# Latent attention: scores from high and low parts in fp32r, and late values placed in the next round

### What does this kernel compute?

```python
q = (rms_norm(c_q, q_norm) @ w_q_up).reshape(b, s, 8, 96)      # 64 plain + 32 rotary
kv = (rms_norm(c_kv, kv_norm) @ w_kv_up).reshape(b, s, 8, 128) # 64 key + 64 value
...
sc = einsum("bqhd,bkhd->bhqk", qn, k_nope) + einsum("bqhd,bkd->bhqk", qr, k_rope)
p = softmax(where(causal, sc * 96 ** -0.5, -inf), axis=-1)
out = einsum("bhqk,bkhd->bqhd", p, v)
```

### Which lines change?

The raw queries are written in halves of 512 tokens, and GpSimd makes high and low parts of keys (in place, the high parts into four tiles of 4 KB) and of queries (in place, one buffer). Each score tile is three fp32r matmuls per 512 keys and the mask. Query and key groups are reordered at the start, and the weight splits on GpSimd are threaded between the new ones. The values of query tiles 4 to 7 are cut in two: key tiles 4 to 7 at the round's end, key tiles 0 to 3 beside tiles 0 to 3 of the next round.

```diff
-        QOP = at("QOP", 88, [P, 2, 2, S])
+        QRAW = at("QRAW", 88, [P, 2, S])
+        QL = at("QL", 88, [P, 2, S], F32R)
+        QH = at("QH", 96, [P, 2, S], F32R)
         KOP = at("KOP", 0, [P, MLA_HEADS, S])
+        KL = at("KL", 0, [P, MLA_HEADS, S], F32R)
+        KH = [[at("KH00", 80, [P, S], F32R), at("KH01", 84, [P, S], F32R)],
+              [at("KH10", 124, [P, S], F32R), at("KH11", 168, [P, S], F32R)]]
...
 # GpSimd
-            Groups("kv").ready(pool, 7)
+            def split_key(head):
+                hi, lo = KH[head // 2 % 2][head % 2], KL[:, head, :]
+                pool.tensor_tensor(hi[:, :], KOP[:, head, :], zero[:, :].to_broadcast([P, S]),
+                                   ALU.add).then_inc(krot_done, 1)
+                pool.wait_ge(krot_done, key_split(head) - 1)
+                pool.tensor_tensor(lo, KOP[:, head, :], hi[:, :].bitcast(F32),
+                                   ALU.subtract).then_inc(krot_done, 1)
+                pool.wait_ge(krot_done, key_split(head))
+            def split_queries(i):
+                for part in range(2):
+                    g, k = query_group(i, part)
+                    g.wait_free(pool, k)
+                    for hh in range(2):
+                        hi, lo, raw = (q[:, hh, halves(part)] for q in (QH, QL, QRAW))
+                        pool.tensor_tensor(hi, raw, zero[:, :].to_broadcast([P, HALF]),
+                                           ALU.add).then_inc(krot_done, 1)
+                        pool.wait_ge(krot_done, query_split(i, part, hh) - 1)
+                        pool.tensor_tensor(lo, raw, hi.bitcast(F32), ALU.subtract).then_inc(krot_done, 1)
+                        pool.wait_ge(krot_done, query_split(i, part, hh))
+            g, k = key_group(0)
+            g.wait_free(pool, k)
+            split_key(0)
+            split_key(1)
+            split_queries(0)
+            g, k = key_group(3)
+            g.ready(pool, k)
             for head in (MLA_HEADS - 2, MLA_HEADS - 1):
                 pool.tensor_copy(KOP[64:128, head, :], KR[64:128, :]).then_inc(krot_done, 1)
-            pool.wait_ge(krot_done, MLA_HEADS)
-            with pool.Fori(UNIT0["mla"] // 2 + 1, FFN_RAW // 2) as i:
+            pool.wait_ge(krot_done, EARLY_ROPE + 14)
+            split(UNIT0["mla"] // 2 + 1, 0, ahead=0)
+            for i in range(1, MLA_HEADS // 2):
+                g, k = key_group(i)
+                g.wait_free(pool, k)
+                split_key(2 * i)
+                split_key(2 * i + 1)
+                split_queries(i)
+                if i == 1:
+                    split(UNIT0["mla"] // 2 + 1, 1, ahead=0)
+            with pool.Fori(UNIT0["mla"] // 2 + 2, FFN_RAW // 2) as i:
...
 # TensorE
+            def scores(i, t, hh):
+                if t in (0, 4):
+                    pe.wait_ge(krot_done, query_split(i, t // 4, hh))
+                n = mla_group(i, t, hh)
+                g.before(pe, n)
+                tokens, key_hi = slice(t * P, (t + 1) * P), KH[i % 2][hh]
+                for h in range(t // 4 + 1):
+                    end = min((h + 1) * HALF, (t + 1) * P)
+                    out, at = g.psum(n)[:, h * HALF:end], slice(h * HALF, end)
+                    pe.matmul(out, QH[:, hh, tokens], key_hi[:, at], start=True, stop=False)
+                    pe.matmul(out, QH[:, hh, tokens], KL[:, 2 * i + hh, at], start=False, stop=False)
+                for h in range(t // 4 + 1):
+                    end = min((h + 1) * HALF, (t + 1) * P)
+                    m = pe.matmul(g.psum(n)[:, h * HALF:end], QL[:, hh, tokens], key_hi[:, h * HALF:end],
+                                  start=False, stop=end != (t + 1) * P)
...
+            for hh in range(2):
+                scores(0, 0, hh)
             for i in range(MLA_HEADS // 2):
                 for t in range(TT):
                     for hh in range(2):
                         if t + 1 < TT:
-                            scores(t + 1, hh)
+                            scores(i, t + 1, hh)
                     if t == TT - 1 and i < 3:
-                        for hh in range(2):
-                            queries(i + 1, hh)
+                        for part in range(2):
+                            queries(i + 1, part)
+                    if t < 4 and i:
+                        past_value(i - 1, t)
                     if t == 4:
-                        early_values(0)
-                    transposes(t, 0)
+                        early_value(i, 0)
+                    transposes(i, t, 0)
                     if 4 <= t < 7:
-                        early_values(t - 3)
-                    transposes(t, 1)
+                        early_value(i, t - 3)
+                    transposes(i, t, 1)
                 if i < 3:
-                    pe.wait_ge(krot_done, 2 * i + 4)
-                    for hh in range(2):
-                        scores(0, hh, i + 1)
-                late_values()
+                    scores(i + 1, 0, 0)
+                own_values(i)
+                if i == 3:
+                    for j in range(4):
+                        past_value(i, j)
+                if i < 3:
+                    scores(i + 1, 0, 1)
...
 # VectorE: the two norms of the state-space branch come after the last value copy
-                else:
-                    dve.wait_ge(tab_done, 2)
-                    ssd_normed(p - 2)
+            for k in range(2):
+                ssd_normed(k)
```

More of the change, by code:

```diff
@@ L594, in diff_neg, with query_group, key_group, token_group @@
             return t + 1 if t < 4 else 4 + 2 * (t - 4) + c + 1
+        def query_group(i, part):
+            return (Groups("mla"), MLA_GROUPS * i + part) if i else (Groups("kv"), 6 + part)
+        def key_group(p):
+            return (Groups("kv"), 2 * p) if p < 3 else (Groups("mla"), 1)
+        def token_group(p):
+            return (Groups("kv"), 2 * p + 1) if p < 3 else (Groups("mla"), 0)
+        EARLY_ROPE = MLA_HEADS - 2
+        def key_split(head):
+            pair, own = head // 2, head % 2 + 1
+            return EARLY_ROPE + 2 * own if pair == 0 else MLA_HEADS + 12 * pair + 2 * own
+        def query_split(i, part, hh):
+            n = 4 * part + 2 * hh + 2
+            return EARLY_ROPE + 4 + n if i == 0 else MLA_HEADS + 12 * i + 4 + n
         def mla_group(i, t, hh):
@@ L1187, in _, with keys @@
             wait_split("kv")
-            g = Groups("kv")
             slot = unit("mla", 0, q=1)
-            def keys(p, k):
+            def keys(p):
+                g, k = key_group(p)
                 g.before(pe, k)
@@ L1194, in keys, with token_values @@
                         w_used[1] if p == 0 else w_used[0] if p == 3 else None).then_inc(g_ready, 1)
-            def token_values(p, k):
+            def token_values(p):
+                g, k = token_group(p)
                 g.before(pe, k)
@@ L1204, in token_values @@
                 m.then_inc(g_ready, 1)
-            for p in range(3):
[L1207 to L1210, removed]
-            g = Groups("mla")
[L1214 to L1221, removed]
@@ L1223, in _, with queries @@
-            wait_split("q")
+            def queries(i, part):
+                own, cut = unit("mla", 1 + i // 2, q=i % 2), halves(part)
+                g, k = query_group(i, part)
+                g.before(pe, k)
+                for hh in range(2):
+                    out = g.psum(k)[:, halves(hh)]
+                    for b in range(2):
+                        n = 4 * (i % 2) + 2 * hh + b
+                        w = slice(n * P, (n + 1) * P)
+                        m = pe.matmul(out, WH[:, own, w], QNH[:, b, cut], start=b == 0, stop=False)
+                        if part == hh == b == 0:
+                            m.then_inc(w_used[1 - i % 2], 1)
+                        pe.matmul(out, WH[:, own, w], QNL[:, b, cut], start=False, stop=False)
+                        m = pe.matmul(out, WL[:, own, w], QNH[:, b, cut], start=False, stop=b == 1)
+                m.then_inc(g_ready, 1)
@@ new lines, in _ @@
+            for p in range(3):
+                keys(p)
+                token_values(p)
+            wait_split("q")
+            for part in range(2):
+                queries(0, part)
+            token_values(3)
+            keys(3)
+            g = Groups("mla")
+            def scores(i, t, hh):
[13 more added lines that the diff above has]
+                                  start=False, stop=end != (t + 1) * P)
+                if i == 3 and t == 0:
+                    m.then_inc(w_used[1 - hh], 1)
+                pe.matmul(g.psum(n)[:, tokens], identb[:, :], aheadb[:, :],
+                          start=False, stop=True).then_inc(g_ready, 1)
@@ new lines, in transposes @@
+            def transposes(i, t, hh):
+                primed(pe, m_prob, i * (2 * TT) + (2 * t + hh + 1))
+                for q in range(t // 4 + 1):
+                    n = mla_bank(t, hh, q)
+                    if n >= 2:
```

(73 more changed lines are left out.)

### What does the profiler show before the change?

The page is one execution under the profiler, slowest core; times in us unless marked ns, Lnnn a source line. Parts: engine busy times, 40 slices in busy tenths (PEclk is TensorE's granted clock), DMA queues, the critical chain, the costliest instruction groups (busy, mean ns, idle before and its releaser), DMA issues.

```text
span 2249.0 us, 27860 instructions
## 1 busy us (share of the span) xinstructions
PE 2174.2 (97%) x9634; PEld 1681.4 (75%) x9634; DVE 1286.1 (57%) x1335; ACT 847.3 (38%) x1352; POOL 1143.7 (51%) x842
## 2 busy tenths in 40 slices
PE   7999999999999999999999999999999999999998
PEld 5777765567688888888887676777777777888787
DVE  6864365536786556555558877666576456311223
ACT  4343255543343333333334354455434424100112
POOL 3533510167666676666668753223245562544475
PEclk9999999999999999999999999999999999999999
DMA  5111000033311111111114320000011111111153
GB/s 205 57 34 42 29 20 10 10 131 122 103 48 56 56 56 56 56 54 48 47 51 155 131 70 29 28 28 28 29 38 47 37 48 36 47 47 47 47 169 122
DMA packets 38356, 139.04 MB, mean 62 GB/s; under 512 B 4357, under 2 KB 4741, under 8 KB 37517
## 3 DMA queue, kind: packets, MB, share of 16 engines
q1 hardware_dynamic: 30960, 111.39, 15.3%
q10 hardware_dynamic: 7324, 26.69, 3.2%
HBM read 121.24 MB, written 16.78 MB: 61 GB/s over the span
## 4 chain that ended last, share of the span: by engine, by line
PE 76%; issue 9%; DVE 5%; ACT 4%; POOL 4%; DMA 1%; SPq 0%; ACTq 0%; POOLq 0%; DVEq 0%
PE PG L873 8%; PE PG L878 8%; PE PG L879 8%; PE PG L1469 5%; PE PG L1475 5%; PE PG L1474 5%; PE PG L1366 2%; PE PG L1368 2%; PE PG L1370 2%; POOL WH L709 2%; PE PO L1540 1%; PE PO L1366 1%; PE PO L1368 1%; PE PO L1370 1%; PE PO L982 1%
## 5 line engine op out<-in xcount | busy, mean ns | idle before, releaser
L709 POOL TENSOR_TENSOR WH<-WR,zero 128x512 fp32r<-128x512 f32 x260 | 301.0, 1158 | 811.6 <-PE PG L873 360.7
L712 POOL TENSOR_TENSOR WL<-WR,WH 128x512 fp32r<-128x512 f32 x260 | 376.7, 1449 | 20.3
L722 POOL TENSOR_TENSOR WL<-WR,WH 128x512 fp32r<-128x512 f32 x169 | 265.4, 1577 | 166.6 <-ACT WH L2161 166.3
L1469 PE MATMUL PG<-HH,WH 128*128 128x512 f32 x544 | 225.9, 415 | 5.7 <-ACTq L2505 2.7
L873 PE MATMUL PG<-HH,WH 128*128 128x512 f32 x528 | 213.2, 404 | 2.1 <-POOL WL L712 1.4
L1475 PE MATMUL PG<-HH,WL 128*128 128x512 f32 x544 | 213.0, 392 | 0.0
L1474 PE MATMUL PG<-HL,WH 128*128 128x512 f32 x544 | 212.0, 390 | 0.0
L879 PE MATMUL PG<-HH,WL 128*128 128x512 f32 x528 | 206.3, 391 | 0.0
L878 PE MATMUL PG<-HL,WH 128*128 128x512 f32 x528 | 206.3, 391 | 0.0
L2161 ACT ACTIVATE WH<-WR 128x512 fp32r<-128x512 f32 x169 | 104.9, 627 | 252.5 <-PE PG L879 74.3
L736 POOL TENSOR_TENSOR WR<-WR 128x512 f32<-128x512 f32 x76 | 117.3, 1543 | 21.5 <-DMA WR<-weights 12.8
(11 more groups left out here) (643 smaller groups left out, 5382.7 us busy)
## 6 DMA issues: line engine op xcount, KB each, us to landing
WR<-weights SPq DMA_DIRECT2D x196, 512.0 KB, 3.5
X<-x_spill ACTq DMA_DIRECT2D x16, 512.0 KB, 4.9
x_spill<-X ACTq DMA_DIRECT2D x6, 1024.0 KB, 5.1
RAW<-x SPq DMA_DIRECT2D x8, 512.0 KB, 8.1
x_spill<-X ACTq DMA_DIRECT2D x1, 4096.0 KB, 12.6
X<-x_spill ACTq DMA_DIRECT2D x1, 4096.0 KB, 12.2
y<-RAW SPq DMA_DIRECT2D x7, 512.0 KB, 5.0
x_spill<-X ACTq DMA_DIRECT2D x4, 512.0 KB, 3.4
```

The lines of the kernel that those rows point to most:

```text
L709: pool.tensor_tensor(WH[:, slot, part], WR[:, slot, part], zero[:, :].to_broadcast([P, HALF]), ALU.add).then_inc(w_hi, 1)
L712: pool.tensor_tensor(WL[:, slot, part], WR[:, slot, part], WH[:, slot, part].bitcast(F32), ALU.subtract).then_inc(w_split, 1)
L722: pool.tensor_tensor(part_of(WL, k), raw, part_of(WH, k).bitcast(F32), ALU.subtract).then_inc(u_lo, 1)
L1469: m = pe.matmul(out, WH[:, slot, w], HH[:, b, cut], start=b == 0, stop=False)
```

### What were the times without the change?

| | us |
|---|---|
| median of 3 runs | 2250.46 |
| profiled execution, its own time | 2250.95 |
| its span in the trace | 2249.0 |
| TensorE matmul busy | 2174.2 (97%) |
| VectorE busy | 1286.1 (57%) |
| ScalarE busy | 847.3 (38%) |
| GpSimd busy | 1143.7 (51%) |

### What did the forecast say?

TensorE was taken to set the pace in the attention rounds. Score tiles -6, moved values -3, stall +8 and vector norms +1 us summed to about 0, giving 2250 us, range 2240 to 2260.

### Did it help?

Slower: a run takes 0.59% more time than it did.

The changed kernel takes 2264.22 us (median of 5 runs, 2262.59 to 2268.39) against 2250.38 us; the ratio is 1.0059, 95% interval 1.0038 to 1.0080. That is 13.8 us slower, and outside the forecast range. The span of the profiled execution is 2260.8 us against 2249.0.

What follows compares the result with a forecast made beforehand.

Steps and rivals of the forecast that it cites:

- cheaper score tiles: Attention rounds: 1024-wide tile saves 0.35 us, 384-wide 0.15; 6 to 12 us of TensorE time over 64 tiles, 6 counted.
- moved values: Attention rounds: moved values only fill short TensorE gaps, perhaps 1 us in each of three rounds; 3 us counted as saved.
- a stall: Between rounds 1 and 2: keys of heads 4 and 5 queue behind a weight split; first score at 386.6 us, 8 lost.
- vector norms: Start of attention: vector norms moved ahead of the first maximum, 1 us lost.
- The step that failed: Attention rounds: of 6 to 12 us TensorE saving, only a third turns into waits for VectorE.
- the wrong row: [rows 3]: a normalisation beside GpSimd takes 1.30 instead of 0.75 us, so a third of the saving becomes VectorE waits.
- The rival: GpSimd splits stretch under VectorE's traffic, all three round ends wait some 8 us: 2272 us; no chance of its own.

### Why was the prediction wrong?

The forecast was no change, 2250 us: 9 us saved by cheaper score tiles and moved values, 8 us lost in a stall, 1 us lost to vector norms. The kernel became 13.8 us slower, 2264.22 against 2250.38 us. The main cause is GpSimd's new work, making high and low parts of keys and queries (the splits). Over half of the loss is one stall of 7.45 us between rounds 1 and 2, because GpSimd makes the next keys behind a weight split that has to wait; low clock behind it (1.3 us) and normalisations held up by GpSimd (1.5 us) follow in round 2. Round 0 lost 4 us, 2.4 of them with a low clock behind waits for ScalarE at its start, and the rest in those waits. The stall was foreseen, so the miss lies in the rounds: the forecast took 8 us from them in sum, and they became 5.0 us longer. (Round times below run from the end of a round's first score tile to that of its last.)

**The stall between rounds 1 and 2 was right.** The forecast said 8 us, as 15.4 us from the first query matmul of round 2, which frees the weight slot, to the round's first score; measured were 13.95 us there, 7.45 us of loss between the rounds, and an idle time of 6.48 us on TensorE in front of that score. Putting the key splits ahead of the weight split (called the reordered kernel below) took it away: 10.91 us between the rounds instead of 17.99. What the forecast left out is that behind the idle time the granted clock was 0.50, 1.2 GHz: from the end of the first score tile of round 2 to that of the second, with values between them, 4.62 us passed instead of 3.31 in round 1.

**The step that failed is that the saving would arrive.** The forecast took 6 to 12 us of TensorE time from the score tiles, let only a third of that turn into waits, for VectorE, and added 3 us from the moved values. The cheaper tiles came: from the first product to the mask a 1024-wide tile takes 1.47 us instead of 1.72 to 1.77 and a 384-wide one 0.61 to 0.64 instead of 0.75, so up to 0.30 and 0.14 us were saved where 0.35 and 0.15 were foreseen (the forecast's 1.4 us had the mask in it, its 1.77 had not). What the forecast had wrong is what TensorE does with the time. Here are the four rounds, each from its first to its last mask (the matmul that ends a score tile), by the distances from one start on TensorE to the next, less the idle times that the trace lists:

| us, four rounds | before | after | difference |
|---|---|---|---|
| score products | 65.1 | 58.1 | -7.0 |
| masks and transposes | 28.2 | 29.6 | +1.4 |
| values | 27.0 | 30.5 | +3.5 |
| listed waits for ScalarE | 1.8 | 7.4 | +5.6 |
| listed waits for VectorE | 1.8 | 3.3 | +1.5 |
| sum | 123.9 | 128.9 | +5.0 |

The waits for ScalarE, which the forecast put at nothing, and the values, whose move it credited with 3 us, take more than the products give (3.0 us of these waits lie at the start of round 0, and 1.7 us of the values at the low clock of round 2). Even an undisturbed round shows it. Round 3 has no key split beside it and a clock of 1.00; there the products take 14.1 us instead of 16.3. The values, of which the late ones are multiplied in five places instead of one run, take 8.8 instead of 8.2 us, and the waits for ScalarE (exponents, copies of transposed tiles) 1.35 instead of 0.26. The round gets from 32.01 to 31.50 us. TensorE still paces it (round 3 from first to last mask, before and then after; the number behind the length is TensorE's busy time):

```profile
421.26:453.27 32.01, 31.37 (x149) 15.95 (x147) 17.80 (x43) 18.94 (x48) 4.64 (x4) 1.00 0.05 18
436.13:467.63 31.50, 29.97 (x172) 18.79 (x172) 20.64 (x42) 18.64 (x48) 12.76 (x11) 1.00 0.06 18
```

With most of the splits taken away in rounds 1 to 3 of the reordered kernel, these rounds stopped at 31.5 us against 32.3, 32.0 and 32.0 before, 0.5 to 0.8 us each with the moved values included, 1.8 us in all; and the three gaps between rounds, but for the stall, are 0.4 us longer each, which takes 1.1 us back. Less than 1 us of the saving arrived in these rounds.

**The price of slow normalisations was taken from the wrong row.** The forecast took a third of the saving, 2 to 4 us, for normalisations that run beside GpSimd, with one of 1024 columns at 1.30 instead of 0.75 us as the measure. That row was the mildest case: it had a GpSimd instruction of 1.04 us beside it. The key splits are single instructions of 1.89 and 2.35 us, and a normalisation of 256 columns beside them takes 1.60 to 1.86 us instead of 0.35, as it ends only about 0.15 us after the instruction does. In round 2 of the changed kernel this is 1.5 us; in the reordered kernel it is 2.2 us in each of rounds 1 and 2. The forecast's amount still came out close: TensorE's listed waits for normalisations rose from 0.75 to 3.30 us in the changed kernel. That is luck, as the row says nothing of how such a wait grows with GpSimd's instruction. With such instructions added to the kernel before, on a scratch tile that nothing reads, that kernel slowed from 2248.96 to 2259.75 us, its two loaded rounds by 7.0 and 2.4 us, its two others not at all. With the reordered kernel's key splits cut into pieces of 256 columns, rounds 1 and 2 fell from 33.7 to 31.5 us each, and the kernel from 9.95 to 3.45 us above the kernel before, each measured on its own chip, though GpSimd did no less. So that single GpSimd instructions hold the normalisations up, and that this costs time, is shown. The Trainium skill, "GPSIMD Engine Reference", section 1 (Specifications), says that GpSimd's SBUF interfaces are shared with VectorE, with contention for VectorE instructions "in a 2-port perf mode or with two SBUF inputs"; "VectorE: DVE Perf Modes", section "Mode 2×_2P — use both read ports for one tensor", counts fp32 tensor_scalar between SBUF tiles among that mode. The normalisation is such an instruction, and the trace agrees: it is slowed, while the maximum, which reads PSUM, takes 0.54 to 0.56 us for 384 columns with GpSimd beside it as without.

**Round 0: the wrong wait was priced.** The forecast gave 1 us to vector norms that now stand ahead of the first maximum. They delayed it to 300.67 us, but the first exponent could not start before 302.20 for another reason: the last key group now stands behind the first queries, ScalarE copied its keys until 300.88 and then loaded its table for 1.28 us, which was out of the way before the change. So TensorE waited 1.87 us for a PSUM buffer that ScalarE was emptying of keys and 1.13 us for the first exponents; it was busy for 1.75 us of 4, and then the granted clock was 0.55 to 0.60 for 8 us. Round 0 lost 3.99 us. With matmuls whose results nobody reads in those gaps of the reordered kernel, the clock stayed at 1.00 and round 0 took 29.17 instead of 31.60 us. The 1.6 us that remain over the old 27.59 are lost at the start: the third score tile came 4.30 us after the first, where it was 2.53, and the rest of the round took 24.87 us, where it was 25.06. In that rest the normalisations took more (13.3 us in the whole round instead of 8.9) and the products less. No run put the key group back to its old place.

**The moved values: the forecast of 1 us a round was wrong in both directions.** In a round with key splits they save 3 us, because they fill the waits that the splits make and keep the clock up: with the values put back to the round's end, rounds 1 and 2 of the reordered kernel grew from 33.7 to 36.6 us and the kernel from 2258.91 to 2266.35 us. In round 3, which has no key split beside it, they saved 0.1 us. They mend what the other half of the change costs.

The rival, that splits stretch under VectorE's traffic and every gap between rounds waits 8 us, was wrong in its mechanism: inside the rounds GpSimd's instructions nearly kept their length, VectorE's did not, and the two other gaps grew by 0.4 us. Only ahead of round 0, off TensorE's path, did the splits stretch: beside a VectorE subtraction of two SBUF tiles a low part took 3.25 us instead of 2.35, and the subtraction 2.65 instead of 1.21.

### What carries over to other kernels?

Before work is given to an idle GpSimd, look at what VectorE does beside it: an SBUF-to-SBUF normalisation may then last as long as the GpSimd instruction beside it, and cutting that into short pieces took most of the harm away here, for about a third more time on GpSimd. An engine that runs in order needs its urgent work ahead of anything that waits for a slot; find each wait in its program and ask what stands behind it. Where TensorE idles some microseconds, price the slower matmuls behind the gap as well as the gap.

### What did the runs show of the hardware that was not expected?

A normalisation of 128 columns, 0.29 us alone, took 2.31 us beside a GpSimd instruction of 2.34 us, and one of 256 columns 0.35 us beside pieces of 256 columns: the wait follows the single instruction. GpSimd itself is not slowed by it to the same degree: the key splits in the rounds took 1.89 to 2.09 us (high) and 2.34 to 2.51 us (low). And a stretch of 4 us with 1.75 us of matmul was followed by a granted clock of 0.55 to 0.60 for 8 us, though TensorE was busy for 3.67 us of the last four.
